# Weight chunks on two queues: the odd ones issued by GpSimd, the even ones by SyncE, in a hybrid decoder block on eight Trainium2 cores

## The chip, the cores and the metric

The kernel runs on the 8 cores of one Trainium2 chip, as one program with different data on each core. The time is that of the slowest core, in microseconds (us) on the device. The engines of a core are TensorE (PE), VectorE (DVE), ScalarE (ACT), GpSimd (POOL) and SyncE (SP); beside them, 16 DMA engines move data between the chip's memory (HBM) and the core's on-chip memory. TensorE's clock has two levels, 1.2 and 2.4 GHz, which the profile shows as granted shares 0.5 and 1.0.

## What is computed

One decoder block over 272 positions (16 learned meta tokens, then 256 of the input) with 2048 columns, all in float32. Cut to what matters:

```python
hn = rms_norm(h, mix_norm_g); proj = hn @ w_in             # 2048 x 3072
pooled = causal_multiscale_pool(xp)                        # xp: first 1024 columns of proj, windows 2, 4, 8, 16
ya = einsum("btgc,gcd->btgd", pooled, pool_w) * pool_scale
glu = xa * sigmoid(xg); cv = causal_depthwise_conv(glu)    # 31 taps
cv = silu(layer_norm(cv)); yb = cv @ conv_pw_w + conv_pw_b
h = h + concatenate([ya, yb]) @ w_out
# PEER: for each of 8 heads the 16 best of 128 x 128 experts, by two sets of 128 keys
q = rms_norm(h) @ peer_wq; s = einsum("bthpd,hpnd->bthpn", q, keys)
expert_idx, gate = best 16 of the 16 x 16 sums of the best 16 of each half, softmax
act = gate * gelu(einsum("rd,rhkd->rhk", xn, down[expert_idx]))
h = h + einsum("rhk,rhkd->rd", act, up[expert_idx])
out = rms_norm(h)[:, 16:]
```

## The kernel before

Each core computes 32 of the 256 positions, and 32 more ahead of them where pooling and convolution look back. It reads all the dense weights: 60 chunks of 1 MiB (128 partitions x 2048 float32), in the order of the list `ORDER`: 24 chunks of `w_in`, then those of `w_out` mixed with 4 of the pointwise matrix (`pw`), then from number 44 on 16 of the query matrix `wq`. Numbers 44 to 51 (wq groups 0 and 1) give the queries of heads 0 to 3, numbers 52 to 59 (from `WQ1` = 52) those of heads 4 to 7. Behind them 64 gathers follow, each of one expert row for each of 128 partitions, 1 MiB too: 32 of the `down` table, then 32 of the `up` table; rows of `up` that another slot also fetches are left out.

All of them go through one ring of `RING` = 16 buffers: load number n uses buffer n % 16, and is issued when load n - 16 has been used (`wait_freed`): by TensorE for a weight chunk (`chunk_used`), by VectorE's dot product for a down row, by TensorE for an up row. TensorE takes the chunks strictly in the order of their numbers.

SyncE issues all 60 chunks on its queue (q1 in the profile). On the same queue stand hT (the input, 0.5 MiB) and vec ahead of chunk 0, `pool_w` (1 MiB) behind chunk 16, and `keys` (1 MiB) behind chunk 52. GpSimd starts with a few constants, then computes the pooling sums of the four windows (lines 341 to 359): 18 small instructions that wait for `xp`, the first two windows for `xp_ready` 1 (ScalarE's copy of input group 4), the others for `xp_ready` 2. TensorE multiplies their results with `pool_w` behind chunk 22 (windows 0 and 1) and behind chunk 26 (windows 2 and 3). Then GpSimd issues the 64 gathers on its own queue (q0). The first 16 need `index` of heads 0 to 3: TensorE folds the queries when chunk 51 has been used, waits for `keys`, and makes the scores (line 663); VectorE's `route(0)` finds the best experts and writes `index` (line 1035). VectorE then does two dot products (line 1050), `route(1)`, and the other 30. The scores of heads 4 to 7 need chunk 59.

Behind chunk 51 its instruction order is folds, scores, then chunk 52. Nothing in the kernel is set by a planner; each engine's order is the written one.

Of the kernel before, what the change touches and what calls it, by code (L numbers as in the profile page):

```python
# [27 lines left out]
WINDOWS = (2, 4, 8, 16)  # L28
# [18 lines left out]
CHUNKS = len(ORDER)  # L47
AT = {step: c for c, step in enumerate(ORDER)}
OUT0, PW0, OUT2, WQ0 = AT["out", 0, 0], AT["pw", 0, 0], AT["out", 0, 2], AT["wq", 0, 0]
WQ1 = AT["wq", 2, 0]  # L50
RING = 16
LAST_ROW = {"in": 3, "out": 3, "pw": 1, "wq": 3}


# [68 lines left out]
def bass_hymba_peer_block(nc, hT_d, weights_d, pool_w_d, down_d, up_d, keys_d, vec_d, grow_d, fg_d, out_d):  # L123
# [13 lines left out]

    ring = [place(f"ring{slot}", [P, CHUNK])[0] for slot in range(RING)]
    xrep, o_xrep = place("xrep", [P, D])
# [91 lines left out]
    def sem(name):  # L231
        return ctx.enter_context(nc.semaphore(name))


    s_ring = [sem(f"ring_loaded{s}") for s in range(RING)]
    s_rows = [sem(f"rows_gathered{s}") for s in range(RING)]
    s_quarter = [[sem(f"quarter_gathered{q}_{b}") for b in range(4)] for q in range(QUARTERED)]
# [47 lines left out]
    def wait_loaded(engine, load):  # L285
        if load < CHUNKS:
            engine.wait_ge(s_ring[load % RING], 16 * (load // RING + 1))
        else:
            engine.wait_ge(s_rows[load % RING], 16 * ((load - CHUNKS) // RING + 1))

    def wait_freed(engine, load):

        if load < CHUNKS:
            engine.wait_ge(chunk_used, load + 1)
        else:
            is_up, tile = GATHERS[load - CHUNKS]
            engine.wait_ge(up_used if is_up else hidden_ready, tile + 1)
# [6 lines left out]
    @block.sync  # L304
    def _(sp):
        sp.dma_start(hT[:], hT_d).then_inc(s_hT, 16)
        sp.dma_start(vec[:], vec_d).then_inc(s_vec, 16)
        for load in range(CHUNKS):
            if load >= RING:
                wait_freed(sp, load - RING)  # L310
            sp.dma_start(ring[load % RING][:, :], weights_d[load]).then_inc(s_ring[load % RING], 16)  # L311
            if load == 0:
                sp.dma_start(grow[:], grow_d).then_inc(s_grow, 16)
            if load == RING:

                sp.wait_ge(sq_sum_ready, 2)
                sp.dma_start(pool_w[:], pool_w_d).then_inc(s_pool_w, 16)
            if load == WQ1:
                sp.dma_start(keys[:], keys_d).then_inc(s_keys, 16)

        sp.wait_ge(xrep_step, 1)
        sp.dma_start(fg[:], fg_d).then_inc(s_fg, 16)
        sp.wait_ge(final, 1)
        sp.dma_start(out_d[:, 0:SHARE], out_sb[:, 0:SHARE]).then_inc(s_out, 16)
        sp.wait_ge(s_out, 16)


    @block.gpsimd
    def _(pool):
        nc.gpsimd.memset(ones[:], 1.0).then_inc(ones_ready, 1)  # L330
        nc.gpsimd.memset(eps, RMS_EPS).then_inc(eps_ready, 1)
        nc.gpsimd.memset(minus_2, -2.0).then_inc(eps_ready, 1)
        nc.gpsimd.memset(later[:], 0.0).then_inc(eps_ready, 1)
        nc.gpsimd.iota(iota[:], [[1, P]], base=0, channel_multiplier=0,
                       allow_small_or_imprecise_dtypes=True).then_inc(iota_ready, 1)
        nc.gpsimd.iota(part_id, [[0, 1]], base=0, channel_multiplier=1,
                       allow_small_or_imprecise_dtypes=True).then_inc(iota_ready, 1)


        step = 0  # L340
        for g, window in enumerate(WINDOWS):
            tiles = slice(2 * g, 2 * g + 2)
            pool.wait_ge(xp_ready, g // 2 + 1)
            src, span = xp, 1
            while span < window:
                dst = sum_b if src is sum_a else sum_a
                lo = 2 * span - 1
                nc.gpsimd.tensor_tensor(dst[:, tiles, lo:SPAN], src[:, tiles, lo:SPAN],  # L348
                                        src[:, tiles, lo - span:SPAN - span], ALU.add).then_inc(pool_step, 1)
                step += 1  # L350
                pool.wait_ge(pool_step, step)
                src, span = dst, 2 * span
            dst = sum_b if src is sum_a else sum_a
            nc.gpsimd.tensor_scalar(dst[:, tiles, OWN:SPAN], src[:, tiles, OWN:SPAN], 1.0 / window, None,
                                    ALU.mult).then_inc(pool_step, 1)
            step += 1
            pool.wait_ge(pool_step, step)
            nc.gpsimd.tensor_tensor(pooled[:, tiles, :], dst[:, tiles, OWN:SPAN], xp[:, tiles, OWN:SPAN],
                                    ALU.subtract).then_inc(pooled_ready, 1)

        bound = nc.gpsimd.to_reg(EXPERTS - 1)
        bound_4 = nc.gpsimd.to_reg(4 * EXPERTS - 1)

        def aim(b):

            tiles = slice(BATCH * b, BATCH * (b + 1))
            pool.wait_ge(same_kept, ROW_END[BATCH * (b + 1) - 1])
            nc.gpsimd.tensor_tensor(later_2[:, tiles, :], later[:, tiles, 0:2], later[:, tiles, 2:4],
                                    ALU.add).then_inc(index_up_step, 1)
            pool.wait_ge(index_up_step, 5 * b + 1)  # L370
            nc.gpsimd.tensor_tensor(skip[:, tiles], later_2[:, tiles, 0], later_2[:, tiles, 1],
                                    ALU.add).then_inc(index_up_step, 1)
            pool.wait_ge(index_up_step, 5 * b + 2)
            nc.gpsimd.tensor_scalar(skip[:, tiles], skip[:, tiles], 1.0, float(EXPERTS), ALU.min,
                                    ALU.mult).then_inc(index_up_step, 1)
            pool.wait_ge(index_up_step, 5 * b + 3)
            if b == 0:
                pool.wait_ge(index_f_ready, 1)
            nc.gpsimd.tensor_tensor(skip[:, tiles], skip[:, tiles], index_f[:, tiles],
                                    ALU.add).then_inc(index_up_step, 1)  # L380
            pool.wait_ge(index_up_step, 5 * b + 4)
            nc.gpsimd.tensor_copy(index_up[:, tiles], skip[:, tiles]).then_inc(index_up_step, 1)
            pool.wait_ge(index_up_step, 5 * b + 5)

        for n, (is_up, i) in enumerate(GATHERS):
            load, quartered = CHUNKS + n, i - (TILES - QUARTERED)
            if not is_up and i % TOPK == 0:
                pool.wait_ge(index_ready, i // TOPK + 1)
            if is_up and i == 0:
                nc.gpsimd.tensor_copy(index_f[:], index[:]).then_inc(index_f_ready, 1)  # L390
            if is_up and i % BATCH == 0:
                aim(i // BATCH)
            if is_up and quartered >= 0:
                for b in range(4):
                    nc.gpsimd.tensor_scalar(index_4[:, quartered, b:b + 1], index_up[:, i:i + 1], 4.0, float(b),
                                            ALU.mult, ALU.add).then_inc(index_4_ready, 1)
            wait_freed(pool, load - RING)
            rows = ring[load % RING]
            if is_up and quartered >= 0:

                pool.wait_ge(index_4_ready, 4)
                for b in range(4):
                    nc.gpsimd.indirect_dma_start(
                        rows[:, b * COLS:(b + 1) * COLS], None, up_d.rearrange("n (b c) -> (n b) c", b=4),
                        bass.IndirectOffsetOnAxis(ap=index_4[:, quartered, b:b + 1], axis=0),
                        bounds_check=bound_4, oob_is_err=False).then_inc(s_quarter[quartered][b], 16)
            elif is_up:
                nc.gpsimd.indirect_dma_start(  # L408
                    rows[:, :], None, up_d, bass.IndirectOffsetOnAxis(ap=index_up[:, i:i + 1], axis=0),
                    bounds_check=bound, oob_is_err=False).then_inc(s_rows[load % RING], 16)  # L410
            else:
                nc.gpsimd.indirect_dma_start(  # L412
                    rows[:, :], None, down_d,
                    bass.IndirectOffsetOnAxis(ap=index[:, i:i + 1], axis=0)).then_inc(s_rows[load % RING], 16)
# [145 lines left out]
    def _(pe):  # L560
# [9 lines left out]
        def products(c, bank, stationary, k0):  # L570
# [4 lines left out]
            for k in range(4):  # L575
                part = k * width % P
                m = matmul(ps[part:part + width, bank, :], stationary[:, k0 + k, :],  # L577
                           ring[c % RING][:, k * COLS:(k + 1) * COLS], start=(r == 0 and k * width < P),
                           stop=(r == LAST_ROW[matrix] and (k + 1) * width + P > 4 * width))
            m.then_inc(chunk_used, 1)  # L580
# [606 lines left out]
```

## Time and profile before

| | us |
|---|---|
| median of 3 runs | 400.07 (399.55 to 400.16) |
| the profiled execution, its time | 399.79 |
| its span on the slowest core (core 3) | 398.2 |
| spans of the 8 cores | 394.8 to 398.2 |
| PE busy | 292.7 (74%) |
| DVE busy | 138.6 (35%) |
| ACT busy | 116.4 (29%) |
| POOL busy | 123.2 (31%) |
| bytes over DMA | 129.61 MB |

The page cuts the span into 40 slices of some 10 us and gives for each the busy tenths of an engine and of the DMA engines. The chain of waits is followed back from the last instruction. A busy share is an average over stages with different limits. "SPq" is the queue of SyncE's own issues; "landing" is the time from the issue of a DMA to its completion. Durations of engines that are not waited for cost nothing.

### The profile page before, as it was taken

To read this page: it belongs to the slowest core of one execution; us is meant where nothing else is said; L and a number is where in the kernel's file an instruction comes from. 1 tells how busy PE (TensorE), PEld (TensorE's weight loads), DVE (VectorE), ACT (ScalarE), POOL (GpSimd) and SP (SyncE) were. 2 spreads that over 40 slices of the span, in tenths; PEclk is the share of its full clock that TensorE was granted. 3 is DMA by queue.
4 is the path that set the end of the run, shared out by engine and by line. 5 is a ranking of instruction groups with operands and counts; after the bars stand their busy time and mean duration, and the time that the engine had idled before them with its cause. 6 is when DMAs were issued, how large, how long until landed. Compare 5 with 4: busy or idle time off the path is not lost.

```text
span 398.2 us, 5636 instructions; the slowest of 8 cores (394.8 to 398.2 us)
## 1 busy us (share of the span) xinstructions
PE 292.7 (74%) x1918; PEld 109.3 (27%) x1918; DVE 138.6 (35%) x230; ACT 116.4 (29%) x237; POOL 123.2 (31%) x140
## 2 busy tenths in 40 slices
PE   0897675888859675667545275888999988989864
PEld 0232222245323111024014031111222434355433
DVE  2400724600100021205221869999998110011001
ACT  2020201001500112010101015888988645440001
POOL 0000000024000000000585017889898644524700
PEclk9999998899675599556555655999999969987995
DMA  7999999999999999999999999999999999999981
GB/s 190 336 341 335 332 348 341 340 340 342 329 352 332 339 347 340 324 346 340 345 337 337 333 338 346 328 341 344 331 329 332 336 346 322 345 339 337 328 291 41
DMA packets 18927, 129.61 MB, mean 325 GB/s; under 512 B 2599, under 2 KB 2983, under 8 KB 3367
## 3 DMA queue, kind: packets, MB, share of 16 engines
q1 hardware_dynamic: 9364, 65.92, 49.0%
q0 software_dynamic: 9392, 63.26, 47.1%
q8 instruction: 17, 0.28, 0.3%
q10 hardware_dynamic: 144, 0.07, 0.1%
q14 instruction: 10, 0.08, 0.1%
HBM read 132.83 MB, written 0.26 MB: 334 GB/s over the span
## 4 chain that ended last, share of the span: by engine, by line
SPq 31%; DMA 23%; PE 22%; DVE 10%; issue 8%; ACT 3%; POOL 1%; DVEq 0%; ACTq 0%; POOLq 0%
SPq L311 29%; DMA ring<-in_weights 18%; DVE ring L1050 7%; PE ps L798 6%; PE ps L781 5%; DMA ring<-in_up,index_up 5%; ACT same L536 3%; PE ps L819 3%; PE ps L809 2%; PE ps L577 1%; PE ps L822 1%; PE ps L651 1%; PE ps L762 1%; POOL ring L408 1%; DVE onehot L1100 1%
## 5 line engine op out<-in xcount | busy, mean ns | idle before, releaser
L412 POOL DMA_INDIRECT ring<-in_down,index x32 | 50.9, 1592 | 126.2 <-PE ps L577 95.3
L536 ACT ACTIVATE same<-ps,small 128x1024 f32<-128x1024 f32 (+7 forms) x80 | 76.5, 962 | 39.3 <-PE ps L781 31.8
L1050 DVE SCALAR_TENSOR_TENSOR ring<-ring,xrep 128x2048 f32<-128x2048 f32 x32 | 71.4, 2288 | 14.0 <-DMA ring<-in_down,index 12.0
L577 PE MATMUL ps<-ring,hg 128*64 128x512 f32 x192 | 50.5, 650 | 28.1 <-DMA ring<-in_weights 27.9
L798 PE MATMUL ps<-same,spread 128*32 128x512 f32 (+3 forms) x288 | 50.3, 591 | 3.7 <-DVE spread L1059 3.7
L781 PE MATMUL ps<-onehot 96*128 96x512 bf16 (+3 forms) x144 | 44.8, 394 | 10.6 <-ACT same L536 9.2
L408 POOL DMA_INDIRECT ring<-in_up,index_up x31 | 38.0, 1226 | 23.7 <-PE ps L822 12.8
L577 PE MATMUL ps<-ring,xg 128*32 128x512 f32 x128 | 28.5, 965 | 22.2 <-DMA ring<-in_weights 22.2
L819 PE MATMUL ps<-ring,spread 128*32 128x384 f32 x248 | 36.2, 554 | 5.7 <-DMA ring<-in_up,index_up 4.2
L577 PE MATMUL ps<-ring,mix 128*32 128x512 f32 x128 | 24.6, 858 | 8.8 <-DMA ring<-in_weights 8.8
L577 PEld LDWEIGHTS ps<-ring,hg 128*64 128x64 f32 x192 | 14.3, 146 | 57.7 <-issue 57.5
L348 POOL TENSOR_TENSOR sum_a<-xp 128x126 f32<-128x126 f32 x4 | 1.6, 394 | 87.1 <-ACT xp L430 87.1
L781 PEld LDWEIGHTS ps<-onehot 96*128 96x128 bf16 x144 | 11.5, 101 | 52.5 <-issue 51.4
L822 PE MATMUL ps<-ring,spread 128*32 128x128 f32 x248 | 19.8, 300 | 0.7 <-issue 0.7
L426 ACT ACTIVATE y_in<-ps,small 128x512 f32<-128x512 f32 x6 | 4.1, 688 | 53.3 <-PE ps L577 53.3
L822 PEld LDWEIGHTS ps<-ring,spread 128*32 128x32 f32 x248 | 12.4, 123 | 15.2 <-issue 13.8
L798 PEld LDWEIGHTS ps<-same,spread 128*32 128x32 f32 x288 | 9.2, 110 | 26.0 <-issue 25.2
L577 PEld LDWEIGHTS ps<-ring,xg 128*32 128x32 f32 x128 | 4.3, 136 | 42.2 <-issue 42.1
L536 ACT ACTIVATION_READ_ACCUMULATOR same<-ps,small 128x1 f32 x80 | 15.7, 197 | 0.0
L1065 DVE COPY extra_sb<-ps 128x512 f32<-128x512 f32 x2 | 1.4, 692 | 38.7 <-PE ps L798 38.7
L877 DVE TENSOR_TENSOR glu<-ps,sig 128x256 f32<-128x256 f32 x2 | 0.8, 425 | 36.6 <-ACT sig L436 36.6
L463 ACT ACTIVATE y_q<-ps,small 128x512 f32<-128x512 f32 x4 | 2.8, 688 | 36.0 <-PE ps L577 28.7
(168 smaller groups left out, 276.5 us busy)
## 6 DMA issues: line engine op xcount, KB each, us to landing
ring<-in_weights SPq DMA_DIRECT2D x60, 1024.0 KB, 33.4
pool_w<-in_pool_w SPq DMA_DIRECT2D x1, 1024.0 KB, 33.2
keys<-in_keys SPq DMA_DIRECT2D x1, 1024.0 KB, 34.6
hT<-in_hT SPq DMA_DIRECT2D x1, 512.0 KB, 5.8
ring<-in_down,index POOLq DMA_INDIRECT x32, 32.3
ring<-in_up,index_up POOLq DMA_INDIRECT x31, 18.8
out<-out_sb SPq DMA_DIRECT2D x1, 192.0 KB, 2.1
vec<-in_vec SPq DMA_DIRECT2D x1, 160.0 KB, 6.2
```

The source lines that it names most:

```text
L311: sp.dma_start(ring[load % RING][:, :], weights_d[load]).then_inc(s_ring[load % RING], 16)
L408: nc.gpsimd.indirect_dma_start(rows[:, :], None, up_d, bass.IndirectOffsetOnAxis(ap=index_up[:, i:i + 1], axis=0), bounds_check=bound, oob ...
L412: nc.gpsimd.indirect_dma_start(rows[:, :], None, down_d, bass.IndirectOffsetOnAxis(ap=index[:, i:i + 1], axis=0)).then_inc(s_rows[load % R ...
L426: nc.scalar.activation(y_in[:, n % 2, :], ps[:, B_IN[n % 2], :], ACT.Copy, scale=rstd1).then_inc(in_kept, 1)
L536: nc.scalar.activation(same[n % len(same)][:, lo - h * SPLIT:hi - h * SPLIT], seen.rearrange("p a c -> p (a c)")[:, lo - h * SPLIT:hi - h ...
L577: m = matmul(ps[part:part + width, bank, :], stationary[:, k0 + k, :], ring[c % RING][:, k * COLS:(k + 1) * COLS], start=(r == 0 and k * w ...
L781: m = matmul(ps[:, B_SAME[u % 2] + cb % 2, first - cb * COLS:COLS], onehot[0:DIGIT_ROWS, i * P:(i + 1) * P], onehot[0:DIGIT_ROWS, first:(c ...
L798: m = matmul(ps[part:part + OWN, B_EXTRA[cb // 4], first - cb * COLS:COLS], spread[:, i, :], same[n % len(same)][:, first - h * SPLIT:(cb ...
L809: m = matmul(ps[:, j // 4, j % 4 * OWN:(j % 4 + 1) * OWN], extra_sb[rows, half, j % 4 * P:(j % 4 + 1) * P], ident[rows, rows], start=True, ...
L819: matmul(ps[b * OWN:(b + 1) * OWN, B_UP[0], 0:HEAD], spread[:, i, :], rows[:, b, 0:PIECES - 1, :], start=False, stop=False)
L822: m = matmul(ps[b * OWN:(b + 1) * OWN, B_UP[1], 0:PIECE], spread[:, i, :], rows[:, b, PIECES - 1, :], start=False, stop=False)
L1050: v_.scalar_tensor_tensor(out=rows, in0=rows, scalar=1.0, in1=xrep[:], op0=ALU.mult, op1=ALU.mult, accum_out=hidden[:, i:i + 1]).then_inc( ...
```

## The change

The chunks with even numbers stay with SyncE, those with odd numbers are issued by GpSimd, on its own queue. The pooling sums become a function `pools(g)` for one window, called from within GpSimd's loop: for windows 0 and 1 behind the issue of chunk 37, for windows 2 and 3 behind that of chunk 41 (`POOL_AFTER`). The waits for a free buffer are the same, on the engine that issues. `pool_w` (behind chunk 16) and `keys` (behind chunk 52) stay with SyncE.

```diff
 RING = 16
+POOL_AFTER = {37: (0, 1), 41: (2, 3)}
...
-        for load in range(CHUNKS):
+        for load in range(0, CHUNKS, 2):
             if load >= RING:
                 wait_freed(sp, load - RING)
             sp.dma_start(ring[load % RING][:, :], weights_d[load]).then_inc(s_ring[load % RING], 16)
...
-        step = 0
-        for g, window in enumerate(WINDOWS):
+        steps = [0]
+
+        def pools(g):
+
+            window, step = WINDOWS[g], steps[0]
             tiles = slice(2 * g, 2 * g + 2)
             pool.wait_ge(xp_ready, g // 2 + 1)
             src, span = xp, 1
...
             pool.wait_ge(pool_step, step)
             nc.gpsimd.tensor_tensor(pooled[:, tiles, :], dst[:, tiles, OWN:SPAN], xp[:, tiles, OWN:SPAN],
                                     ALU.subtract).then_inc(pooled_ready, 1)
+            steps[0] = step
+
+        for load in range(1, CHUNKS, 2):
+            if load >= RING:
+                wait_freed(pool, load - RING)
+            nc.gpsimd.dma_start(ring[load % RING][:, :], weights_d[load]).then_inc(s_ring[load % RING], 16)
+            for g in POOL_AFTER.get(load, ()):
+                pools(g)
```

SyncE around `keys`, in the kernel before. The name `ring4` is buffer 4 of the ring, here with chunk 52; `ring0` ahead of it holds chunk 48 and `ring7` at the end chunk 55.

```order
L311 DMA ring0_43<-in_weights 128x2048
L311 DMA ring1_44<-in_weights 128x2048
L311 DMA ring2_45<-in_weights 128x2048
L311 DMA ring3_46<-in_weights 128x2048
L311 DMA ring4_47<-in_weights 128x2048
L319 DMA keys_64<-in_keys 128x2048
L311 DMA ring5_48<-in_weights 128x2048
L311 DMA ring6_49<-in_weights 128x2048
L311 DMA ring7_50<-in_weights 128x2048
```

The same place on SyncE in the changed kernel, from chunk 48 on.

```order
L312 DMA ring0_43<-in_weights 128x2048
L312 DMA ring2_45<-in_weights 128x2048
L312 DMA ring4_47<-in_weights 128x2048
L320 DMA keys_64<-in_keys 128x2048
L312 DMA ring6_49<-in_weights 128x2048
L312 DMA ring8_51<-in_weights 128x2048
```

`keys` still stands behind chunk 52, but with 27 chunks ahead of it on this queue where there were 53; chunks 49, 51, 53 and 55 have left it.

GpSimd around the first pair of pooling sums, in the kernel before: the last constant, then windows 0 and 1.

```order
L336 IOTA small_85 128x1
L348 TENSOR_TENSOR sum_a_73<-xp_72 128x2x63
L354 TENSOR_SCALAR sum_b_74<-sum_a_73 128x2x32
L358 TENSOR_TENSOR pooled_75<-sum_b_74,xp_72 128x64
L348 TENSOR_TENSOR sum_a_73<-xp_72 128x2x63
L348 TENSOR_TENSOR sum_b_74<-sum_a_73 128x2x61
L354 TENSOR_SCALAR sum_a_73<-sum_b_74 128x2x32
L358 TENSOR_TENSOR pooled_75<-sum_a_73,xp_72 128x64
```

The same on GpSimd in the changed kernel, from the issue of chunk 35 (`ring3`) to that of chunk 41 (`ring9`).

```order
L369 DMA ring3_46<-in_weights 128x2048
L369 DMA ring5_48<-in_weights 128x2048
L352 TENSOR_TENSOR sum_a_73<-xp_72 128x2x63
L358 TENSOR_SCALAR sum_b_74<-sum_a_73 128x2x32
L362 TENSOR_TENSOR pooled_75<-sum_b_74,xp_72 128x64
L352 TENSOR_TENSOR sum_a_73<-xp_72 128x2x63
L352 TENSOR_TENSOR sum_b_74<-sum_a_73 128x2x61
L358 TENSOR_SCALAR sum_a_73<-sum_b_74 128x2x32
L362 TENSOR_TENSOR pooled_75<-sum_a_73,xp_72 128x64
L369 DMA ring7_50<-in_weights 128x2048
L369 DMA ring9_52<-in_weights 128x2048
```

The sums now stand behind 19 DMA issues and have 11 more behind them; before, they had none ahead of them on this engine, and the gathers behind them.

## Rows read from the trace of the kernel before

**Rows 1.** The page: span, busy time, slices of the DMA engines, packets

```profile
span 398.2 us, 5636 instructions; the slowest of 8 cores (394.8 to 398.2 us)
...
PE 292.7 (74%) x1918; PEld 109.3 (27%) x1918; DVE 138.6 (35%) x230; ACT 116.4 (29%) x237; POOL 123.2 (31%) x140
...
DMA  7999999999999999999999999999999999999981
...
DMA packets 18927, 129.61 MB, mean 325 GB/s; under 512 B 2599, under 2 KB 2983, under 8 KB 3367
```

**Rows 2.** The chain that ended last: start us, us, what

```profile
168.08 38.32 DMA ring<-in_weights
...
370.33 18.85 DMA ring<-in_up,index_up
```

**Rows 3.** Windows of core 3: stretch, PE busy, clock, DMA share, GB/s

```profile
6.00:9.00 3.00, 0.00 (x0) 1.00 0.77 228
9.00:190.00 181.00, 133.79 (x666) 0.81 1.00 339
...
197.00:207.00 10.00, 3.49 (x20) 0.50 0.99 337
...
240.00:380.00 140.00, 123.05 (x930) 0.91 0.99 336
```

**Rows 4.** SyncE's weight loads (line 311), then keys (319): ns, first start, landing

```profile
L311 SPq DMA_DIRECT2D ring<-in_weights x60: 345/2699/5362, 2.0 to 168.1; - x60
...
DMA to landing us min/median/max: 9.1/33.4/35.3
...
L319 SPq DMA_DIRECT2D keys<-in_keys x1: 2362/2362/2362, 146.4 to 146.4; - x1
...
DMA to landing us min/median/max: 34.6/34.6/34.6
```

**Rows 5.** Timelines of PE, DVE and POOL: start, us, engine line op

```profile
174.94 1.94 PE L577 MATMUL ps<-ring,xg 128*32 128x512 f32 x8 [1.49 <-DMA ring<-in_weights]
...
181.15 1.21 PE L663 MATMUL ps<-keys,qT 128*32 128x128 f32 x11
...
206.53 1.93 PE L577 MATMUL ps<-ring,xg 128*32 128x512 f32 x8 [4.36 <-DMA ring<-in_weights]
...
182.94 0.50 DVE L988 MAX8 sv<-ps 128x8 f32<-128x128 f32 x2 [20.38 <-PE ps L663]
...
191.52 0.18 DVE L1035 SCALAR_TENSOR_TENSOR index<-chosen 128x16 uint32<-128x16 f32 x1
...
192.66 1.18 POOL L412 DMA_INDIRECT ring<-in_down,index  x1 [95.06 <-PE ps L577]
```

**Rows 6.** Queues in 0:207 and 192:197 of core 3, then 197:200 of core 6

```profile
DMA packets 9620, 68.75 MB, mean 332 GB/s; under 512 B 1061, under 2 KB 1189, under 8 KB 1317
...
q0 software_dynamic: 391, 2.92, 4.2%
...
q0 software_dynamic: 2, 0.02, 1.3%
...
q0 software_dynamic: 66, 0.54, 57.9%
q1 hardware_dynamic: 60, 0.47, 40.6%
```

**Rows 7.** Timeline of POOL: the gather that waits for a slot

```profile
240.60 4.46 POOL L412 DMA_INDIRECT ring<-in_down,index  x1 [10.11 <-DVE ring L1050]
```

**Rows 8.** Timeline of POOL, then PE: the pooling sums and their products

```profile
81.00 0.40 POOL L348 TENSOR_TENSOR sum_a<-xp 128x126 f32<-128x126 f32 x1 [79.24 <-ACT xp L430]
...
97.28 0.32 POOL L358 TENSOR_TENSOR pooled<-sum_a,xp 128x64 f32<-128x64 f32 x1
...
85.58 1.97 PE L601 MATMUL ps<-pooled,pool_w 128*128 128x32 f32 x16
...
99.01 2.52 PE L601 MATMUL ps<-pooled,pool_w 128*128 128x32 f32 x16
```

## The prediction

> **What bounds the kernel now.** I read the page's slices first: from the second to the thirty-eighth slice the DMA engines are busy nine tenths or more, while PE is busy 74% of the span [rows 1]. The windows give the rate: 339 GB/s from 9 to 190 us, 336 from 240 to 380 us [rows 3]. It is the same whether SyncE's queue (q1) carries the bytes, as up to 197 us, or GpSimd's (q0), as after 207 us, and in the stretch in which both carry it is 337. The chain of waits says the same: its long links are transfers (38.3 us before the gathers, 18.9 at the end), and the last gather lands at 389.2 us [rows 2]. So the kernel is a stream of 129.61 MB at one rate. **The end moves only if the stream runs faster, or has a hole.** One load of 1 MiB (1.049 MB) is 1.049 / 0.339 = 3.09 us of it.
>
> The place where a hole can open is the change of phase. Up to load 59 the stream is weights, asked for without any result. The first gather needs `index`, which needs the scores of matrix groups 0 and 1, which need load 51 and `keys`. The timelines show that chain [rows 5]: load 51 starts on PE at 174.94, two folds follow, the scores start at 181.15, VectorE's routing at 182.94, `index` is written at 191.52, GpSimd issues at 192.66. Only 2 packets of q0 start before 197 us [rows 6], so the gathers' bytes flow from 197.0, 4.3 us behind their issue.
>
> How long could the weights have gone on alone? By 207 us, 68.75 MB had moved, 2.92 MB of them on q0 [rows 6]. Without those the weights end at 207 - 2.92/0.337 = 198.3 us, as a mean over the engines. On the slowest engine the last load landed at 206.4 [rows 2]; there q1 had to share from 197 on, alone it would have been done at 197 + 9.4/2 = 201.7. **So today the gathers come 1.3 us before the average engine runs dry, and 4.7 before the slowest.** That is the slack of the whole change.
>
> **The change, part by part.**
> SyncE's issues: 30 fewer. Their durations (median 2.7 us, the shortest 0.35 [rows 4]) are the queue pushing back: an issue takes about as long as a load's transfer of 3.09 us. A shorter issue brings no byte sooner while the engines are busy, so this is worth nothing in the steady stretch. Now up to eight loads of each queue are out at once, 16 instead of about 33.4/3.09 = 11.
>
> GpSimd's issues: 30 more. The trace has no plain DMA of GpSimd; the nearest row is a gather of the same 1 MiB, 1.18 us for the first [rows 5]. It may also be cheaper, down to SyncE's shortest of 0.35 us, or dearer, to the 4.46 us of a gather that the queue held back [rows 7]. I take 1.2 us: 30 x 1.2 = 36 us on an engine that was idle, under a lead of eight loads (8 x 6.2 us at half rate). Cover: the lead. It is gone only above 6.2 us an issue, and even then the other queue has the engines.
>
> The pooling sums: before, from 81.00 to 97.60 us in two pairs [rows 8], on an idle engine. Now the first pair stands behind the issue of load 37, which waits until load 21 is used, the second behind load 41, which waits for 25. PE wants the first pair behind load 22 (85.58) and the second behind load 26 (99.01). Price at most 1.2 us and a few tenths twice, on PE, which waits for data there anyway; what is queued behind the sums (loads 39 and 43) is late by the sums' own length, under 10 us for both pairs as 18 instructions of some 0.4 us stand there, under a lead of some 49 us. Taken as nothing.
>
> **The order in which the loads land is what moves.** Before, q1 alone served everything in the order of issue. Now two queues share. What share do they get? On core 6, from 197 to 200 us, both had work on most engines: 66 packets of q0, 60 of q1 [rows 6], nearly one to one. Core 3 had 92 to 44 there, but its q1 was already empty on many engines. The Trainium skill, page "DMA: Bandwidth & Descriptors", section "Queues, rings and completion order", has each engine go round robin over the queues by packets; by that rule the split would be one to one, and core 6's rows agree.
>
> With equal shares, count what must be served before the scores can start. Both counts leave out hT and vec, which are done when q0's bytes begin (issue at 1.8 plus 4.3 us gives 6.1). Before, `keys` was the 55th MiB: loads 0 to 52, pool_w, keys. Now q1 serves 27 even loads, pool_w and keys = 29 MiB first, and q0, which never runs empty as its loads are up to eight ahead, 29 more: 58. That is 3 MiB more, 3 x 3.09 = 9.3 us. Before, `keys` landed at 146.4 + 34.6 = 181.0 [rows 4], just when PE wanted it at 181.15. So nothing hides the delay. Load 51, in q0, is early. The chain behind `keys` (scores, 8.6 us of routing, issue, first bytes) moves with it: first gather bytes at 197.0 + 9.3 = **206.3 us**.
>
> The hole is then 206.3 - 198.3 = 8.0 us on the average engine and 206.3 - 201.7 = 4.6 on the slowest. Which counts? If a common rate limits, the mean; if the slowest engine does, the smaller. I take the middle, 6.3. After it the stream is as before: the second index depends on PE and VectorE work that isn't later (loads 52 to 59 lie ready, 8 x 1.94 us on PE from 192 give 208, as load 59 did before), and gather 18 is issued at 240.6 [rows 7], when 18 gathers stand ahead of it, 18 x 3.09 us of stream behind a start at 206.3: no second hole.
> At the start the stream runs at 228 GB/s from 6 to 9 us [rows 3]; if the second queue fills that, 3 x (1 - 228/339) = 1.0 us is won, if it can't, 0. I take 0.5.
>
> **Sum:** +6.3 - 0.5 = +5.8 us. The profiled execution took 399.79 us (span 398.2 and 1.6 around it), the median of the runs is 400.07. Forecast 405.6 by the profiled one, **405.9 us** by the median.
>
> **Rivals.**
> A, uneven shares, a larger hole. If q1 is favoured, the even loads run ahead until the slots stop them, and load 51 waits for 32 MiB of q1 and 26 of q0, 58 where it was 53: 5 x 3.09 = 15.4 us on a chain with no slack there, hole 14.1 us on the mean engine. If q0 is favoured, all 30 odd loads go ahead of `keys`: 59 for 55, 12.4 us, hole 11.1. For it: no row shows plain loads from GpSimd beside SyncE's. Against: core 6. Time 407 to 414.
> B, a share that suits both. With q0's share s, `keys` lands after 29/(1 - s) MiB and load 51 after 26/s, where it was 55 and 53. At s = 0.48 each is about 1 MiB late, 3 us, which decides: a hole of 1.7 us on the mean engine and none on the slowest. With 0.5 to 1.0 us won at the start that is 399.1 to 400.4. For it: 0.48 lies close to one half. Against: it must hold to a hundredth or so over 190 us.
> C, the other side: **the fuller queues move more**. Place: the whole weight phase. 16 loads out instead of 11 might raise 339 GB/s to 342 and above; 1% over 190 us is 1.9 us, with the start 2.9, so 397.2 if the order costs nothing. With the forecast's hole the rate would have to rise by 3% to end on this side. Against: two queues together moved 337 GB/s [rows 3], not more.
> D, the order costs nothing: the same bytes at the same rate, with the chain up to `index` covered after all, give 400.1. Against it stands the 1.3 us of slack. The Trainium skill, same page, section "Issuing engines are not separate DMA queues", says that issuing on several engines only saves the sequencers' time; by that rule D is what comes.
>
> **How the numbers follow.** Forecast with a hole of 3 to 9 us: 0.50. A: 0.18. B: 0.12 (0.04 of it faster). C: 0.09. D: 0.06. A small hole, under 3 us: 0.05. Slower 0.73, same 0.14, faster 0.13, where 0.2% (0.8 us) is about what a measurement of this kernel can tell from no change. The range goes from 399.0, the better end of B, to 412.5, A without its worst end, and leaves out C and a third of A, some 0.15.
>
> **What the profile after would show.** `keys` lands near 190 us and PE waits for it, about 9 us, before its first score matmul; `index` near 201, the first gather issued at 202; between 198 and 206 us the GB/s slices sag, and after it 336 again; the last gather lands near 395. In the weight phase q0 and q1 move equal bytes. Wrong if q0 or q1 is steadily ahead (A), if `keys` lands by 184 (B, D), or if the rate of 9 to 190 us is off 339 by more than 1% (C).

## The result and the profile after

The changed kernel takes 405.09 us (median of 4 runs, 404.53 to 405.97), the kernel before 400.12 (4 runs, 399.55 to 400.92): a ratio of 1.0126, 95% interval 1.0106 to 1.0147, so **5.0 us slower**. Forecast were 405.9 us and slower with a chance of 0.73. Its profiled execution took 404.78 us, with a span of 403.0 us on its slowest core, core 2.

The page, in the lines that answer to [rows 1]:

```profile
span 403.0 us, 5636 instructions; the slowest of 8 cores (399.1 to 403.0 us)
...
DMA  7999999999999999999689999999999999999991
GB/s 219 320 349 335 343 342 337 342 343 338 325 348 335 337 349 331 345 343 337 216 271 309 342 348 342 343 336 344 344 304 333 342 340 340 334 347 343 302 316 52
DMA packets 18927, 129.62 MB, mean 322 GB/s; under 512 B 2599, under 2 KB 2983, under 8 KB 3367
...
q0 software_dynamic: 13712, 94.73, 69.4%
q1 hardware_dynamic: 5044, 34.46, 25.6%
```

The bytes are the same, 129.62 MB against 129.61. q0 now carries 94.73 MB and q1 34.46. The GB/s line is the one to read: from the second slice to the nineteenth, which ends at 191 us, it stands between 320 and 349, then come 216, 271 and 309, then 342 again. In the line above it, the busy tenths of the DMA engines, the only slices below 9 but for the first and the last stand there too, 6 and 8. There is one hole, and it stands at the change of phase. The windows show how deep it is (core 2; stretch, PE busy, its clock, DMA share, GB/s), beside [rows 3]:

```profile
9.00:190.00 181.00, 126.92 (x646) 0.84 1.00 339
190.00:197.00 7.00, 4.91 (x32) 0.74 0.94 321
197.00:207.00 10.00, 7.65 (x60) 0.84 0.54 173
207.00:214.00 7.00, 2.78 (x24) 0.50 0.96 288
240.00:380.00 140.00, 121.58 (x923) 0.90 0.99 336
```

From 9 to 190 us and from 240 to 380 us the rates are 339 and 336 GB/s, to the digit those of before. In the ten microseconds behind 197 only 173 GB/s flowed, with the DMA engines half idle. Core 2 has the deepest hole; the same window shows 173 to 265 GB/s over the eight cores, 220 as a mean, where the kernel before has 332 to 348.

Then the chain that opens the hole, in the timelines of PE, DVE and POOL, against [rows 5]; the first row holds loads 50 and 51 together, the third the first scores:

```profile
176.46 3.64 PE L589 MATMUL ps<-ring,xg 128*32 128x512 f32 x16 [4.43 <-DMA ring<-in_weights]
...
182.46 1.89 PE L663 MATMUL ps<-fold,y_q 128*128 128x32 f32 x8 [0.52 <-ACT qT L479]
188.35 1.09 PE L675 MATMUL ps<-keys,qT 128*32 128x128 f32 x14 [4.00 <-DMA keys<-in_keys]
...
198.35 0.17 DVE L1047 SCALAR_TENSOR_TENSOR index<-chosen 128x16 uint32<-128x16 f32 x1
...
199.45 1.06 POOL L424 DMA_INDIRECT ring<-in_down,index  x1 [43.14 <-DVE index L1047]
```

and the keys themselves, in their own rows:

```profile
L320 SPq DMA_DIRECT2D keys<-in_keys x1: 471/471/471, 135.4 to 135.4; - x1
...
  PE ps L675: 4.0, 1
...
DMA to landing us min/median/max: 52.8/52.8/52.8
```

`keys` was issued 11 us earlier than before (135.4 against 146.4), and took 52.8 us instead of 34.6: it landed at 188.2 instead of 181.0. These two are the slowest core of each execution, core 2 and core 3. As a mean over the eight cores `keys` landed at 188.1 against 179.9, 8.2 us later. PE stood 4.0 us waiting for it (4.0 to 6.5 over the cores), and everything behind moved along. The first gather was issued at 199.45 (before 192.66); as a mean over the cores it is 199.3 against 191.5, 7.8 us later.

The shares of the queues, core 2, from 50 to 100 us and from 100 to 150 us:

```profile
q1 hardware_dynamic: 1166, 8.50, 49.8%
q0 software_dynamic: 1166, 8.49, 49.7%
...
q1 hardware_dynamic: 1157, 8.42, 50.7%
q0 software_dynamic: 1155, 8.41, 49.2%
```

8.50 to 8.49 MB and 8.42 to 8.41: one to one (on all eight cores within 0.07 MB), as core 6's two rows in [rows 6] had let expect, and as the round robin does that the Trainium skill describes on its page "DMA: Bandwidth & Descriptors", section "Queues, rings and completion order".

GpSimd's issues and its sums (line 369 and the first sum, core 2):

```profile
1.77 4.44 POOL L369 DMA_DIRECT2D ring<-in_weights  x8
...
88.75 0.53 POOL L369 DMA_DIRECT2D ring<-in_weights  x1 [4.10 <-PE ps L589]
89.30 0.41 POOL L352 TENSOR_TENSOR sum_a<-xp 128x126 f32<-128x126 f32 x1
```

Eight loads are issued in 4.44 us, 0.55 us each.

### The profile page after: what moved, and what is told of

Read it like the earlier page. It is cut to its first block, busy times and chain, and to the rows that moved or that the text cites. A ratio compares the mean times of both kernels' runs of the same rounds, so it can differ in the third digit from the quotient of the medians.

```text
span 403.0 us, 5636 instructions; the slowest of 8 cores (399.1 to 403.0 us)
## 1 busy us (share of the span) xinstructions
PE 287.6 (71%) x1918; PEld 110.9 (28%) x1918; DVE 139.1 (35%) x230; ACT 116.4 (29%) x237; POOL 141.9 (35%) x170
## 2 busy tenths in 40 slices
DMA packets 18927, 129.62 MB, mean 322 GB/s; under 512 B 2599, under 2 KB 2983, under 8 KB 3367
## 3 DMA queue, kind: packets, MB, share of 16 engines
q0 software_dynamic: 13712, 94.73, 69.4%
q1 hardware_dynamic: 5044, 34.46, 25.6%
## 4 chain that ended last, share of the span: by engine, by line
DMA 56%; PE 19%; issue 7%; DVE 7%; another core or an unknown queue 4%; POOL 4%; ACT 1%; SPq 0%; DVEq 0%; ACTq 0%; POOLq 0%
DMA ring<-in_weights 38%; DMA ring<-in_down,index 12%; DMA ring<-in_up,index_up 7%; PE ps L589 5%; PE ps L831 4%; POOL ring L424 4%; PE ps L810 3%; PE ps L793 2%; DVE ring L1062 2%; PE ps L834 2%; PE ps L663 1%; PE ps L821 1%; DVE onehot L1112 1%; PE ps L601 0%
## 5 line engine op out<-in xcount | busy, mean ns | idle before, releaser
L589 PE MATMUL ps<-ring,hg 128*64 128x512 f32 x192 | 52.4, 682 | 31.9 <-DMA ring<-in_weights 31.9
L369 POOL DMA_DIRECT2D ring<-in_weights x30 | 16.3, 549 | 129.5 <-PE ps L589 129.5
L420 POOL DMA_INDIRECT ring<-in_up,index_up x31 | 41.5, 1339 | 24.0 <-PE ps L834 11.6
L831 PE MATMUL ps<-ring,spread 128*32 128x384 f32 x248 | 39.0, 628 | 10.9 <-DMA ring<-in_up,index_up 10.9
L589 PE MATMUL ps<-ring,xg 128*32 128x512 f32 x128 | 21.1, 776 | 14.7 <-DMA ring<-in_weights 14.7
L589 PE MATMUL ps<-ring,mix 128*32 128x512 f32 x128 | 22.3, 797 | 10.9 <-DMA ring<-in_weights 10.8
L834 PEld LDWEIGHTS ps<-ring,spread 128*32 128x32 f32 x248 | 12.7, 136 | 18.4 <-issue 17.5
L831 PEld LDWEIGHTS ps<-ring,spread 128*32 128x32 f32 x248 | 9.1, 126 | 17.3 <-issue 16.4
## 6 DMA issues: line engine op xcount, KB each, us to landing
keys<-in_keys SPq DMA_DIRECT2D x1, 1024.0 KB, 52.8
```

The lines of the kernel that those rows point to most:

```text
L369: nc.gpsimd.dma_start(ring[load % RING][:, :], weights_d[load]).then_inc(s_ring[load % RING], 16)
L420: nc.gpsimd.indirect_dma_start(rows[:, :], None, up_d, bass.IndirectOffsetOnAxis(ap=index_up[:, i:i + 1], axis=0), bounds_check=bound, oob ...
L831: matmul(ps[b * OWN:(b + 1) * OWN, B_UP[0], 0:HEAD], spread[:, i, :], rows[:, b, 0:PIECES - 1, :], start=False, stop=False)
L834: m = matmul(ps[b * OWN:(b + 1) * OWN, B_UP[1], 0:PIECE], spread[:, i, :], rows[:, b, PIECES - 1, :], start=False, stop=False)
```

## The experiments

The first four kernels were run beside a kernel before of 400.30 us on their chip, the last four beside 400.83. The two theories: **the hole comes from the order of landing** (keys, and what stands ahead of it on its queue), or **GpSimd's queue costs something in itself**.

### keys on the other queue

```diff
             if load == WQ1:
-                sp.dma_start(keys[:], keys_d).then_inc(s_keys, 16)
...
+            if load == WQ1 - 1:
+                nc.gpsimd.dma_start(keys[:], keys_d).then_inc(s_keys, 16)
```

> The changed kernel, with keys issued by GpSimd behind load 51 instead of by SyncE behind load 52. Theory (the hole comes from keys landing late, as it stands behind 27 even loads and pool_w on a queue that gets half the bytes): keys is now the 27th MiB of q0, loads 50 and 51 are both used by 180, so the scores start at 184.3, when the folds are done, 4.0 us earlier than in the changed kernel; first gather issued near 195.4, and the time falls by about 4 us to 401. Rival (the loss comes from GpSimd's issues and transfers as such, or from the deeper queues): nothing moves, 405.

Measured: 401.02 us, ratio to the kernel before 1.0018 (1.0000 to 1.0036). Two rows of its profiled core, core 3:

```profile
182.92 1.13 PE L675 MATMUL ps<-keys,qT 128*32 128x128 f32 x10
...
194.49 1.06 POOL L424 DMA_INDIRECT ring<-in_down,index  x1 [36.90 <-DVE index L1047]
```

The scores start at 182.9 without a wait for keys, the first gather is issued at 194.5. One DMA of 1 MiB on the other queue takes back 4.3 of the 5.0 us (1.26% against 0.18%). The slices of its page have no hole at the change of phase:

```profile
GB/s 214 309 346 337 339 341 342 342 337 338 327 344 340 329 347 337 339 337 338 333 341 329 341 337 339 339 337 337 343 323 331 333 333 339 331 341 337 333 305 54
```

All 30 odd loads and all sums are where the changed kernel has them; they can account for at most the rest, 0.7 us (0.0 to 1.4 by the interval).

### The same delay without GpSimd

```diff
-            if load == WQ1:
+            if load == WQ1 + 3:
                 sp.dma_start(keys[:], keys_d).then_inc(s_keys, 16)
```

This is the kernel before, with one number changed.

> The kernel before, all loads on SyncE, with keys issued behind load 55 instead of 52: 3 MiB later, the same delay that two equal queues give it, with nothing on GpSimd. Theory: keys lands near 190, the first gather is issued near 201, the same hole, about 405. Rival (GpSimd's queue costs, the order of landing does not): 400, as before.

Measured: 405.53 us, ratio 1.0106 (1.0086 to 1.0125). The row of the scores, and the windows, core 2:

```profile
189.55 1.09 PE L663 MATMUL ps<-keys,qT 128*32 128x128 f32 x14 [9.44 <-DMA keys<-in_keys]
```

```profile
197.00:207.00 10.00, 7.22 (x40) 0.71 0.54 148
207.00:214.00 7.00, 3.78 (x34) 0.69 0.93 277
```

PE waits 9.44 us for keys, and the same hole opens: 148 GB/s where the changed kernel has 173 on the same core, 203 against 220 as a mean over the cores. As a mean `keys` landed 8.7 us later than in the kernel before and the first gather was issued 8.4 us later. So the loss can be had with a single queue (the two intervals overlap). The other theory had forecast 400.

### Two queues for the first half only

```diff
-        for load in range(0, CHUNKS, 2):
+        for load in [c for c in range(CHUNKS) if c % 2 == 0 or c >= 32]:
...
-        for load in range(1, CHUNKS, 2):
+        for load in range(1, 32, 2):
```

The odd loads from 33 on count on semaphores of their own, and the sums follow GpSimd's last load.

> Odd loads by GpSimd only up to load 31, all later ones by SyncE in the order of before; the pooling sums stand behind GpSimd's last load. Theory: the order from load 32 on has mended itself long before keys, so there is no hole and only the fuller start is left, 0.3 MB or 0.8 us by 9 us: 399.3. Rival (two queues cost something while they run): half of the 5 us of loss, 402 to 403.

Measured: 400.66 us, ratio 1.0004 (0.9989 to 1.0019). The slices of its page (core 2):

```profile
GB/s 191 332 338 339 337 338 347 341 339 321 329 352 332 333 347 338 343 344 316 347 337 343 339 329 343 345 340 324 335 338 328 339 325 342 343 333 332 336 290 48
```

There is no hole, and no loss that the times show from the stretch in which both queues run; the 402 of the rival did not come. But the 0.8 us of gain that I had looked for is not there either; the reason stands below.

### All loads through GpSimd

```diff
-        for load in range(0, CHUNKS, 2):
...
-                sp.dma_start(pool_w[:], pool_w_d).then_inc(s_pool_w, 16)
-            if load == WQ1:
-                sp.dma_start(keys[:], keys_d).then_inc(s_keys, 16)
+        sp.dma_start(grow[:], grow_d).then_inc(s_grow, 16)
...
-        for load in range(1, CHUNKS, 2):
+        for load in range(CHUNKS):
             if load >= RING:
                 wait_freed(pool, load - RING)
             nc.gpsimd.dma_start(ring[load % RING][:, :], weights_d[load]).then_inc(s_ring[load % RING], 16)
+            if load == RING:
+                pool.wait_ge(sq_sum_ready, 2)
+                nc.gpsimd.dma_start(pool_w[:], pool_w_d).then_inc(s_pool_w, 16)
+            if load == WQ1:
+                nc.gpsimd.dma_start(keys[:], keys_d).then_inc(s_keys, 16)
```

> All 60 loads, pool_w and keys issued by GpSimd on q0, in the order of before; SyncE issues hT, vec and grow alone. Theory (only the order of landing matters): keys lands at 181 as before, no hole as the gathers stand right behind load 59, 400 within 1 us. Rival (plain loads through GpSimd's queue run slower or start later): 402 or more, with less than 339 GB/s from 9 to 190 us.

Measured: 400.26 us, ratio 1.0006 (0.9982 to 1.0029). Core 2's window:

```profile
9.00:190.00 181.00, 134.53 (x670) 0.82 1.00 339
...
197.00:207.00 10.00, 6.60 (x31) 0.50 1.00 341
```

339 GB/s from 9 to 190 us, like SyncE's queue. As a mean over the cores the first gather is issued at 191.2 (before 191.5). The theory that plain loads cost more through GpSimd's queue has fallen: the 402 or more that it forecast did not come.

### keys later still

```diff
-            if load == WQ1:
+            if load == WQ1 + 4:
                 sp.dma_start(keys[:], keys_d).then_inc(s_keys, 16)
```

This and the three that follow are edits of the changed kernel.

> The changed kernel with keys later still on SyncE's queue, behind load 56 instead of 52. Theory: q1 has 31 MiB up to keys, q0 all of its 30, 61 in all where it was 58, so keys lands 9.3 us later, near 197.5, the first gather is issued near 209, and the whole delay goes into the hole: 405.1 + 9 = 414. Rival (the hole has another cause, such as the deeper queue of weights or TensorE's work behind it): 405 to 407.

Measured: 415.55 us, ratio 1.0363 (1.0341 to 1.0386), which is 14.5 us over the kernel before. The slices of its core 5, and its wait for keys:

```profile
GB/s 193 330 341 333 346 332 345 342 337 326 337 333 339 340 339 342 332 337 342 97 134 291 337 341 337 341 347 337 345 337 305 330 330 341 342 345 346 309 304 58
```

```profile
199.26 1.09 PE L675 MATMUL ps<-keys,qT 128*32 128x128 f32 x14 [15.56 <-DMA keys<-in_keys]
```

The hole is now two slices of 97 and 134 GB/s and one of 291. The first gather is issued at 209.5 as a mean over the cores, 10.2 us later than in the changed kernel, and the time is longer by 9.5 us (3.63% less 1.26%). Once the stream is dry, each microsecond of delay costs about one.

### keys earlier on the same queue

```diff
-            if load == WQ1:
+            if load == WQ1 - 6:
                 sp.dma_start(keys[:], keys_d).then_inc(s_keys, 16)
```

> The changed kernel with keys earlier on SyncE's queue, behind load 46 instead of 52. Theory of equal shares by queue: keys is early, but now it stands ahead of load 50 on q1, which becomes its 28th MiB, served as the 56th of all instead of the 54th; loads 50 and 51 start on TensorE near 182.7 instead of 176.5, the scores near 190.7 instead of 188.4, and the time rises by 2 us to 407. Rival (keys alone is late, so loading it earlier mends it): scores at 184.3, 401.

Measured: 406.85 us, ratio 1.0149 (1.0128 to 1.0170). PE's timeline, core 2; the first row holds loads 50 and 51, the last the first scores:

```profile
181.95 2.76 PE L589 MATMUL ps<-ring,xg 128*32 128x512 f32 x16 [3.00 <-DMA ring<-in_weights]
184.64 1.92 PE L663 MATMUL ps<-fold,y_q 128*128 128x32 f32 x8
...
188.90 1.13 PE L675 MATMUL ps<-keys,qT 128*32 128x128 f32 x10
```

PE does not wait for keys any more, and yet the scores start at 188.9, since load 50 has come 5.5 us later than in the changed kernel (181.95 against 176.46). Asking earlier for the transfer that was late has mended nothing; it has pushed back its neighbour. The intervals of this ratio and of the changed kernel's own overlap (1.0128 to 1.0170, 1.0106 to 1.0147), so that the further 2 us of the expectation are not shown by the times. The expectation was also too late with the scores, 190.7 where 188.9 came. The first gather is later too, 200.3 against 199.3 as a mean. What is shown is that the 401 of the rival did not come.

### pool_w on the other queue

```diff
-            if load == RING:
-
-                sp.wait_ge(sq_sum_ready, 2)
-                sp.dma_start(pool_w[:], pool_w_d).then_inc(s_pool_w, 16)
...
+            if load == RING + 1:
+                pool.wait_ge(sq_sum_ready, 2)
+                nc.gpsimd.dma_start(pool_w[:], pool_w_d).then_inc(s_pool_w, 16)
```

> The changed kernel with pool_w issued by GpSimd behind load 17 instead of by SyncE behind load 16; keys stays where it is. Theory: q1 has 28 MiB up to keys instead of 29, so keys is the 56th of all instead of the 58th and lands 6.2 us earlier, at 182; load 51 becomes the 54th, the folds are done at 184.3 as in the changed kernel and set the scores, 4 us earlier than in it: 401. Rival (only keys' own place counts, not what else stands on its queue): 405.

Measured: 401.10 us, ratio 1.0013 (0.9998 to 1.0028). The scores of its core 6:

```profile
184.11 1.13 PE L674 MATMUL ps<-keys,qT 128*32 128x128 f32 x10
```

184.1, where 184.3 was expected. `keys` is where it was, behind load 52 on SyncE's queue; a transfer that was issued over 100 us earlier (`pool_w`, at 18.1 us in the changed kernel, `keys` at 135.4) has left that queue, and the loss is gone but for the 0.5 us of the ratio, whose interval holds 1. `keys` landed at 182.2 as a mean over the cores, where 182 was expected. It is the sum of bytes ahead on the queue that decides.

### The sums at another place

```diff
-POOL_AFTER = {37: (0, 1), 41: (2, 3)}
+POOL_AFTER = {33: (0, 1), 37: (2, 3)}
```

> The changed kernel with the pooling sums behind loads 33 and 37 instead of 37 and 41, so that GpSimd waits for xp with its next loads behind it, for some 15 us the first time. Theory (GpSimd's lead of eight loads covers it, the sums cost nothing): 405, within 1 us of the changed kernel. Rival (a GpSimd that stands still starves TensorE or the DMA engines): 2 us or more above it.

Measured: 406.13 us, ratio 1.0123 (1.0093 to 1.0153), by its ratio the changed kernel's own 1.0126. POOL's timeline, core 6:

```profile
68.70 0.53 POOL L369 DMA_DIRECT2D ring<-in_weights  x1 [6.06 <-PE ps L589]
85.94 0.39 POOL L352 TENSOR_TENSOR sum_a<-xp 128x126 f32<-128x126 f32 x1 [16.71 <-ACT xp L442]
...
89.46 1.14 POOL L369 DMA_DIRECT2D ring<-in_weights  x2 [0.19 <-issue]
```

GpSimd stood for 16.7 us before the first sum, with two loads behind it that it then issued at once, and neither the time nor the first gather (199.3 as a mean, as in the changed kernel) moved.

## Bytes and times together

Since the end is set by a stream at one rate, the bytes moved by 230 us, behind the hole, should foretell the time. This is the mean over the eight cores of each profiled execution, from the bytes of all DMA packets from 0 to 230 us, with the lack against the kernel before turned into time at 339 GB/s:

```
kernel                 first gather, us   MB by 230 us   lack, us   time by the ratio, us
before                      191.5            76.47          -             -
all_q0                      191.2            76.53        -0.2          +0.2
split_32b                   190.9            76.37         0.3          +0.2
keys_q0                     194.4            76.26         0.6          +0.7
pool_w_q0                   195.3            76.21         0.8          +0.5
changed kernel              199.3            74.93         4.5          +5.0
sums_earlier                199.3            74.91         4.6          +4.9
one_queue_keys_late         199.9            74.71         5.2          +4.2
keys_after_46               200.3            74.58         5.6          +6.0
keys_after_56               209.5            71.47        14.7         +14.5
```

The lack and the time agree within 1.0 us in every row. In the five rows of the lower half the lack is the delay of the first gather less 3.1 to 3.3 us (for instance 7.8 - 4.5, 8.4 - 5.2, 18.0 - 14.7): that is the slack that the kernel before had. It lies between the two that the prediction worked out, 1.3 us for the average engine and 4.7 for the slowest. The edge is not sharp: in keys_q0 the first gather is 2.9 us later, less than this slack, and 0.6 us of bytes are lacking all the same.

## Where the prediction held and where a step failed

- **The stream sets the end.** Held: same bytes, the same rates to 1 GB/s from 9 to 190 and from 240 to 380 us, and the table above.
- **Equal shares.** Held on core 2 to 0.01 MB in 50 us, on every core to 0.07. Rivals A and B, which needed other shares, are out.
- **`keys` late by 9.3 us.** The mechanism held, the size was a little too large: as a mean over the cores it landed 8.2 us later, and the first gather came 7.8 us later. About 0.6 us of the difference is not the sharing: the same 3 MiB of delay on a single queue moved the landing by 8.7 us. The rest goes the way of q1's head start, 8.29 MB to 7.34 by 50 us on core 2, of which hT and vec are 0.69; the other 0.26 MB are 0.8 us. That this is the rest is argued, not tested.
- **"Load 51, in q0, is early", and PE waits some 9 us for keys.** Here a step failed. I had followed the odd load and forgotten the even one beside it. Load 50 stands on q1 behind pool_w, as its 27th MiB, so the two started on PE at 176.46 on core 2 and at 176.0 as a mean, where load 51 alone had started at 174.94 on core 3 and at 173.8 as a mean. The folds ended at 184.35, and PE's wait for keys was 4.0 us, not 9. In one_queue_keys_late, where no load before `keys` had changed its place, the wait was the 9.4 us that the prediction had in mind. The miss did not touch the sum, as keys came last all the same. The same count of 27 MiB on one of the queues goes with the 3 to 4 us by which the first gather of keys_q0 and pool_w_q0 is still late, and with the late load 50 of keys_after_46.
- **The dates behind keys.** With keys some 2 us earlier than forecast, `index` was written at 198.35 (near 201 was forecast) and the first gather issued at 199.45 (202).
- **The hole of 6.3 us**, the middle between the mean engine and the slowest. The middle came out well: the slack was 3.2 where it gave 3.0. That is in part luck, as no row favoured the middle over either end, and no run shows why the slack is 3.2. The term came out as 4.5 (by bytes) to 5.0 (by time) because of the smaller delay.
- **0.5 us won at the start.** Wrong, no gain is seen. I had read the 228 GB/s of core 3 from 6 to 9 us as the ramp of one queue, but it is the lowest of the eight cores. Their mean in this stretch is 258 GB/s before and 259 after, and by 9 us 1.73 MB had moved in either kernel (1.54 to 1.87 over the cores before, 1.59 to 1.87 after). split_32b, which should have shown the gain alone, has a ratio of 1.0004.
- **The sum.** Its +5.8 us stand against 5.0 measured. Part of this closeness is chance: the hole was taken 1.3 us too large by time, and the 0.5 us won at the start, which did not come, hid some of it.
- **GpSimd's issues and sums at nothing.** Held. An issue took 0.55 us, less than half of the 1.2 that I took from a gather's row, and a stop of 16.7 us cost nothing.
- **Rival C (more bytes from fuller queues)** is out: 339 GB/s with 11 loads out and with 16, where it needed 342. **Rival D**, by which the order costs nothing, is out for the changed kernel; but the rule behind it, in the Trainium skill on its page "DMA: Bandwidth & Descriptors", section "Issuing engines are not separate DMA queues", agrees with the rate from 9 to 190 us, which is 337 to 339 GB/s as a mean over the cores in every run, whichever engine issued. The 5.0 us lie in the order of landing.

No kernel here beats the one before.

## What to carry to other kernels

When a stream of transfers sets the time, look at it where its source changes, and work out how many microseconds the next source has in hand there: that number, here about 3 us of 400, is what a change of order may use up for almost nothing. Here a second queue did not make the saturated stream faster (339 GB/s with one queue and with two). While both queues had work it gave each half, so that what stood behind n MiB on its own queue landed behind about 2n MiB. Before splitting loads over queues, count the bytes ahead of each transfer that something waits for, the odd ones out (a table, a mask, keys) above all, and put them so that the counts stay those of the single queue.

## What the runs showed of the hardware that was not expected

The two queues held back their issuing engine at different numbers of loads. With all 60 loads on GpSimd (the run all_q0, groups by line of POOL, core 2: out<-in xcount, busy us, mean ns, idle before and its releasers) none of them was held up:

```profile
L358 POOL DMA_DIRECT2D ring<-in_weights x60 | 32.1, 546 | 106.6 <-PE ps L583 105.4 <-issue 1.2
```

The keys of that run needed 50.0 us from issue to landing, at 3.09 us a load 16 of them in the queue, and the issues still took 0.55 us, about half of the 0.94 to 1.18 of an unhindered gather (core 3 of the kernel before, 192 to 204 us). SyncE's queue made an issue last 2.7 us with 11 out [rows 4]; with eight, in the changed kernel, this is what it took (line 312, ns min/median/max):

```profile
L312 SPq DMA_DIRECT2D ring<-in_weights x30: 327/328/1119, 2.0 to 152.9; - x30
```

Where SyncE's queue begins to hold its engine back, between eight and 11 loads, no run shows. The rate took no notice: 339 GB/s with 11 loads out on one queue, with 16 on the other, and with 8 on each.
